# A stage's bias rows written into PSUM by ScalarE, and four spots reordered by halves

## The edit

The biases of v groups 2 to 5 are no longer added by products. Four broadcast loads on the SyncE queue, behind the 18 chunks, bring them as 128x512 tiles (`bias_bc`); ScalarE waits for all four after the gelu of group 0, and writes each into the group's PSUM banks two groups ahead (`preset_v`); TensorE waits for `bias_set` before such a group. The ext work of group 0 (its load, transposes, statistics and products) moves behind the window products, and its products behind those of group 1. At the end of stage 1 the products of the last output group are ordered by half, and the addition, transposes and `hT` of each half follow one another. The output projection of layer 1 is done in two pieces of 256 columns, each with its own addition, transposes and `hT`. A table load of ScalarE in the attention moves behind the eviction of `attT`. SPLIT goes from 2 to 3.

```diff
-WARM = (4, 3)
+WARM = (2, 3)
+
+EXT_AT = 2
+
+PRESET = 2
...
-SPLIT = 2
+SPLIT = 3
...
-            sp.dma_start(x_ext[:], a["x_ext"]).then_inc(x_in[1], DONE)
             for n in range(FIRST):
+                if n == EXT_AT:
+                    sp.dma_start(x_ext[:], a["x_ext"]).then_inc(x_in[1], DONE)
...
+            sp.wait_ge(hi_done, AHEAD)
+            for g in range(PRESET, V_GROUPS):
+                sp.dma_start(bias_bc[:, g - PRESET, :], a["bias_rows"][ROW_V + g].partition_broadcast(P)).then_inc(
+                    bias_bc_in, DONE)
...
+            def preset_v(g):
+
+                bank = 4 + 2 * (g % 2)
+                act.wait_ge(v_gelu, 2 * (g - 1))
+                nc.scalar.activation(ps[:, bank, :], bias_bc[:, g - PRESET, :], ACT.Copy)
+                for j in range(2):
+                    rows = slice(j * EXT, (j + 1) * EXT)
+                    ins = nc.scalar.activation(ps[rows, bank + 1, 0:V_PIECE],
+                                               bias_bc[rows, g - PRESET, j * V_PIECE:(j + 1) * V_PIECE], ACT.Copy)
+                ins.then_inc(bias_set, 1)
...
+                if i == PER_GROUP - 1:
+                    act.wait_ge(ext_sum_mm, 1)
+                    nc.scalar.activation(ext_rstd[:], ps[:, 3, P:P + EXT], ACT.Sqrt, scale=1.0 / D,
+                                         bias=eps[:]).then_inc(std_done, 1)
+                    nc.scalar.preload_act_table(ACT.Gelu)
                 if i and i % PER_GROUP == 0:
                     gelu_v(i // PER_GROUP - 1)
+                    if i == PER_GROUP:
+                        act.wait_ge(bias_bc_in, (V_GROUPS - PRESET) * DONE)
+                    if i // PER_GROUP + 1 < V_GROUPS:
+                        preset_v(i // PER_GROUP + 1)
...
-            def add_products(n_half, whole, n_whole):
+            def evict_hT(k, n_tr, half):
+
+                dve.wait_ge(tr_done, n_tr + half)
+                blocks = slice(half * HALF_BLOCKS, (half + 1) * HALF_BLOCKS)
+                nc.vector.tensor_tensor(
+                    hT[:, blocks, :], ps[:, half, :].rearrange("p (c t) -> p c t", t=P),
+                    gain_cols[:, k - N_FFN0 + 1, blocks].unsqueeze(2).broadcast_to([P, HALF_BLOCKS, P]),
+                    ALU.mult).then_inc(hT_done, 1)
+
+            def add_and_turn(n_half, whole, n_whole, k, n_tr):
...
                     nc.vector.tensor_tensor(x[:, cut], x[:, cut], ps[:, ACC + half, :], ALU.add).then_inc(x_added, 1)
+                    evict_hT(k, n_tr, half)
...
+            def ext_group(g):
+                bank = 5 + 2 * (g % 2)
+                for q in range(PER_GROUP):
+                    mm = ext_products(AT_V + PER_GROUP * g + q, q, bank)
+                    if q == PER_GROUP - 1 and g < PRESET:
+                        mm = ext_bias(g, bank)
+                    mm.then_inc(pe_done, 1)
+
             for g in range(V_GROUPS):
                 bank = 4 + 2 * (g % 2)
-                if g >= 2:
-
-                    pe.wait_ge(v_gelu, 2 * (g - 1))
+                if g >= PRESET:
+
+                    pe.wait_ge(bias_set, g - PRESET + 1)
                 for q in range(PER_GROUP):
                     n = AT_V + PER_GROUP * g + q
                     if n < PER_GROUP and n % 2 == 0:
                         pe.wait_ge(hT_lo_done, n // 2 + 1)
                     win_products(n, q, bank)
                 if g == 0:
+                    turn_ext()
                     pe.wait_ge(own_sum_r_done, 1)
                     pe.wait_ge(bias_lo_done, 1)
+                if g < PRESET:
+                    add_bias(ps[:, bank, :], ROW_V + g, stop=False)
+                if g == 1:
                     pe.wait_ge(hT_ext_done, 1)
-                add_bias(ps[:, bank, :], ROW_V + g)
-                for q in range(PER_GROUP):
-                    mm = ext_products(AT_V + PER_GROUP * g + q, q, bank + 1)
-                    if q == PER_GROUP - 1:
-                        mm = ext_bias(g, bank + 1)
-                    mm.then_inc(pe_done, 1)
+                    ext_group(0)
+                if g:
+                    ext_group(g)
...
+                if i < SG_GROUPS - 1:
+                    for k in range(GROUP_BLOCKS):
+                        for half in range(HALVES):
+                            mm = out_product(k, half)
+                        mm.then_inc(pe_done, 1)
+                else:
+
+                    for k in range(GROUP_BLOCKS):
+                        mm = out_product(k, 0)
+                    mm.then_inc(half_done, 1)
+                    for k in range(GROUP_BLOCKS):
+                        if k == GROUP_BLOCKS - 1:
+                            transposes(x, x_added, 0, 0)
+                        out_product(k, 1).then_inc(pe_done, 1)
...
+            for piece in range(2):
+                for m in range(DC):
+                    n = AT_WO + m
+                    chunk_in(pe, n)
+                    for j in range(COPIES):
+                        at_col = j * QUARTER + piece * PIECE
+                        mm = nc.tensor.matmul(ps[j * OWN:(j + 1) * OWN, WO_BANK[piece], 0:PIECE], attT[:, m, :],
+                                              raw[:, n % RAW, at_col:at_col + PIECE], start=False, stop=m == DC - 1,
+                                              skip_group_check=True)
+                    if piece:
+                        mm.then_inc(pe_done, 1)
+                        if m == DC // 2:
+                            turn_xq(0)
+                if piece == 0:
+                    mm.then_inc(first_piece_mm, 1)
```

More of the change, by code:

```diff
@@ L271, in build @@
         g0 = region(9 * KB)
+        bias_bc, = within(g0, g0 + 9 * KB, ("bias_bc", [P, V_GROUPS - PRESET, HALF], F32))
         gb, = within(g0, g0 + 9 * KB, ("gb", [P, GB, 2, GROUP_DIM], F32))
@@ L303, in half_cut, with piece_cut @@
             return slice(half * HALF, (half + 1) * HALF)
+        PIECE = QUARTER // 2
+        WO_BANK = (OWN_ACC, 2)
+        def piece_cut(piece):
+            return slice(piece * PIECE, (piece + 1) * PIECE)
         own_hT = hT[:, 0:PAIRS, :].rearrange("p c (j t) -> p c j t", t=OWN)
@@ L316, in build @@
         win_done = sem("win_done")
+        bias_bc_in = sem("bias_bc_in")
+        bias_set = sem("bias_set")
+        first_piece_mm = sem("first_piece_mm")
         gain1_in = sem("gain1_in")
@@ L362, in slot_place @@
             return n % UV, n // UV + 1
-        HT_AFTER = {N_FFN0: HALVES, N_MIX1: 2 * HALVES, N_FFN1: 2 * HALVES + 1}
+        HT_AFTER = {N_FFN0: HALVES, N_MIX1: 2 * HALVES, N_FFN1: 2 * HALVES + 2}
         def by_pieces(v, g):
@@ L400, in _ @@
             sp.dma_start(gain[:], a["ffn0"].partition_broadcast(P)).then_inc(gain_in, DONE)
+            sp.wait_ge(bias_set, V_GROUPS - PRESET)
             for i, g in enumerate(GROUP_ORDER):
@@ L588, in _ @@
             norm_root(N_WIN, 1)
-            act.wait_ge(x_in[1], DONE)
-            nc.scalar.activation(h_ext[:], x_ext[:], ACT.Square, accum_out=ext_ssq[:]).then_inc(ext_ssq_done, 1)
             split_hi(0)
@@ L593, in _ @@
             split_hi(1)
[L594 to L597, removed]
+            evict_hT_hi(1)
             split_hi(2)
-            evict_hT_hi(1)
+            act.wait_ge(x_in[1], DONE)
+            nc.scalar.activation(h_ext[:], x_ext[:], ACT.Square, accum_out=ext_ssq[:]).then_inc(ext_ssq_done, 1)
             split_hi(3)
@@ L681, in _ @@
                 nc.scalar.activation(sink_e[:, some], sink_e[:, some], ACT.Exp).then_inc(prob_exp, 1)
-            nc.scalar.preload_act_table(ACT.Sqrt)
             for e in range(2):
@@ L689, in _ @@
                                  ACT.Copy).then_inc(attT_done, 1)
-            act.wait_ge(xq_done, 1)
+            nc.scalar.preload_act_table(ACT.Sqrt)
+            act.wait_ge(xq_done, 2)
             nc.scalar.activation(aq_sb[:], xq[:], ACT.Square, accum_out=ssq[:, N_FFN1, 0:1]).then_inc(xq_ssq_done, 1)
@@ L956, in _ @@
             evict_hT_lo(0)
+            scale_xT(1)
+            split_lo(1)
+            evict_hT_lo(1)
+            split_lo(2)
+            dve.wait_ge(ext_ssq_done, 1)
+            nc.vector.tensor_scalar(diag[:, 0, :], ident[:], ext_ssq[:], None, ALU.mult).then_inc(ext_diag_done, 1)
+            split_lo(3)
             nc.vector.tensor_tensor(own_sum_r[:], ident[:, 0:BIAS_ROWS], ident[:, BIAS_ROWS:2 * BIAS_ROWS],
                                     ALU.add).then_inc(own_sum_r_done, 1)
[L959 to L971, removed]
             dve.wait_ge(bias_hi_done, 1)
@@ L977, in _, with turn_ext @@
             nc.vector.tensor_copy(pair_row[:], pair_at[:]).then_inc(pair_row_done, 1)
+            def turn_ext():
+                dve.wait_ge(std_done, N_EXT + 1)
+                nc.vector.reciprocal(ext_rstd[:], ext_rstd[:]).then_inc(rstd_done, 1)
+                dve.wait_ge(rstd_done, N_EXT + 1)
+                dve.wait_ge(tr_done, HALVES + 1)
+                for c in range(DC):
+                    at_col = c % HALF_BLOCKS * P + c // HALF_BLOCKS * EXT
```

(146 more changed lines are left out.)

2 lines of the change are left out of this document (removed).

## The program it belongs to

```
h = rmsnorm(x); z = gelu(h @ w_in + b_in); u, v = split(z)      # 1024 -> 2 x 3072
v = layernorm(v); sv = w_s (chunk-causal, 8 groups) @ v + b_s
x = x + (u * sv) @ w_out + b_out
x = x + peer(rmsnorm(x))      # q = h @ w_query; top 16 of 16384 experts in each of 8 heads;
                              # sum over 128 experts of gelu(h . u_e) * gate_e * v_e
x = x + attention(rmsnorm(x)) # 16 heads, 4 kv heads, sinks, then @ w_o + b_o
x = x + peer(rmsnorm(x)); y = rmsnorm(x)
```

## The kernel as it stood

| what | us |
|---|---|
| time, median of 3 | 719.68 (719.25 to 719.79) |
| the profiled execution's own time | 718.85 |
| its span, slowest core (4) | 717.1 |
| spans of cores 0, 2, 6 | 716.6, 716.1, 715.9 |
| spans of the odd cores | 654.7 to 656.4 |
| products of the v groups, from the first to the first of the u groups | 12.96 to 75.1 |
| last product of stage 1 | 157.2 |
| first product of the output projection of layer 1 | 526.4 |
| last product of the last slot | 711.1 |

### Profiler output for the unedited kernel

The page is one execution under the profiler, slowest core; times in us unless marked ns, Lnnn a source line. Parts: engine busy times, 40 slices in busy tenths (PEclk is TensorE's granted clock), DMA queues, the critical chain, the costliest instruction groups (busy, mean ns, idle before and its releaser), DMA issues.

```text
span 717.1 us, 7004 instructions; the slowest of 8 cores (654.7 to 717.1 us)
## 1 busy us (share of the span) xinstructions
PE 586.0 (82%) x2072; PEld 280.6 (39%) x2072; DVE 524.2 (73%) x1231; ACT 200.1 (28%) x437; POOL 299.1 (42%) x257
## 2 busy tenths in 40 slices
PE   8999999994999999787787868878986676667665
PEld 4677777773566544232232323223533231101111
DVE  5738799976968788686968778666236879787565
ACT  5637687652031303020020202002132130202001
POOL 0123443323444455364454635446224456535430
PEclk9999999998899999999999999999999798865667
DMA  8999899987999999999999999999996999999995
GB/s 247 338 356 393 332 359 345 346 306 245 421 421 420 422 421 421 420 422 422 420 422 421 423 419 422 421 421 418 420 410 241 423 420 422 421 422 421 420 422 202
DMA packets 43461, 277.68 MB, mean 387 GB/s; under 512 B 5728, under 2 KB 6240, under 8 KB 12320
## 3 DMA queue, kind: packets, MB, share of 16 engines
q0 software_dynamic: 35936, 257.18, 88.0%
q1 hardware_dynamic: 7488, 20.07, 8.5%
HBM read 276.97 MB, written 0.26 MB: 387 GB/s over the span
## 4 chain that ended last, share of the span: by engine, by line
DMA 33%; PE 32%; DVE 20%; issue 8%; ACT 4%; POOL 2%; SPq 0%; DVEq 0%; POOLq 0%; ACTq 0%
DMA uv<-experts,expert 29%; PE ps L1317 9%; DVE gain L915 5%; PE ps L1147 3%; PE ps L1212 3%; PE ps L1176 3%; DMA raw<-pairs,pair_row 3%; PE ps L1149 3%; PE ps L1148 3%; DVE w_lo L740 3%; PE ps L1323 2%; DVE diag L936 2%; PE ps L1255 2%; DMA raw<-stream 1%; ACT w_hi L513 1%
## 5 line engine op out<-in xcount | busy, mean ns | idle before, releaser
L474 POOL DMA_INDIRECT uv<-experts,expert x188 | 225.7, 1201 | 250.7 <-PE ps L1317 140.8
L1317 PE MATMUL ps<-uv,diag 128*128 128x512 f32 x512 | 248.2, 615 | 57.9 <-DVE diag L936 57.3
L915 DVE CUSTOM_DVE_ANT_0 gain<-uv,h_sb 128x1024 f32<-128x1024 f32 x192 | 234.7, 1223 | 57.0 <-DMA uv<-experts,expert 56.8
L1317 PEld LDWEIGHTS ps<-uv,diag 128*128 128x128 f32 x512 | 90.4, 191 | 198.1 <-DVE diag L936 131.3
L565 ACT ACTIVATE act_v<-dot 128x1 f32<-128x1 f32 x192 | 38.9, 202 | 361.2 <-DVE dot L915 361.0
L1323 PE MATMUL ps<-uv,diag 128*64 128x512 f32 x256 | 96.5, 850 | 52.0 <-DVE diag L936 50.8
L452 POOL DMA_INDIRECT raw<-pairs,pair_row x53 | 63.8, 1204 | 136.5 <-PE ps L1176 54.9
L740 DVE TENSOR_TENSOR w_lo<-raw,w_hi 128x1024 fp32r<-128x1024 f32 x72 | 85.0, 1218 | 25.3 <-ACT w_hi L513 24.7
L513 ACT ACTIVATE w_hi<-raw 128x1024 fp32r<-128x1024 f32 x72 | 75.2, 1059 | 34.4 <-PE ps L1149 17.4
L936 DVE TENSOR_SCALAR diag<-ident,act_v,gate 128x128 f32<-128x128 f32 x128 | 45.3, 354 | 34.0 <-ACT act_v L565 34.0
L1323 PEld LDWEIGHTS ps<-uv,diag 128*64 128x64 f32 x256 | 16.1, 171 | 127.3 <-DVE diag L936 123.9
(11 more groups left out here) (225 smaller groups left out, 541.7 us busy)
## 6 DMA issues: line engine op xcount, KB each, us to landing
raw<-stream SPq DMA_DIRECT2D x18, 512.0 KB, 14.5
gb<-ln_gb SPq DMA_DIRECT2D x8, 384.0 KB, 8.8
uv<-experts,expert POOLq DMA_INDIRECT x188, 16.5
keys<-keys SPq DMA_DIRECT2D x2, 1024.0 KB, 9.0
raw<-pairs,pair_row POOLq DMA_INDIRECT x53, 10.6
ws_rows<-ws_rows SPq DMA_DIRECT2D x1, 768.0 KB, 20.9
x_sb<-x_win SPq DMA_DIRECT2D x1, 512.0 KB, 4.2
ws<-ws SPq DMA_DIRECT2D x1, 512.0 KB, 23.3
```

Of the source, the lines that this page charges most:

```text
L474: pool.indirect_dma_start(uv[:, n % UV, :], None, a[f"experts{layer}"], bass.IndirectOffsetOnAxis(expert[:, s:s + 1], 0), bounds_check=EXP ...
L915: nc.vector.tensor_tensor_reduce(gain[:], uv[:, r, 0:D], h[:], 1.0, 0.0, ALU.mult, ALU.add, dot[:, s:s + 1]).then_inc(dot_done, 1)
L1317: mm = nc.tensor.matmul(ps[:, ACC + half, :], diag[:, at_diag, :], uv[:, r, D + half * HALF:D + (half + 1) * HALF], start=s == 0, stop=last)
```

## Forecast, written ahead of the run

TensorE was taken to bound the v groups, where it would now wait for bias tiles, and transfers the end of layer 0. The sum was 719.7 + 15 - 5 = 730 us, range 722 to 736.

## Measured

Slower: a run takes 2.3% more time than it did.

The changed kernel takes 736.48 us (735.11 to 739.81, 4 runs) against 719.73 us for the kernel before. The ratio is 1.0232, with a 95% interval of 1.0195 to 1.0268: slower by 16.8 us. The profiled executions differ by 16.3 us: 735.11 against 718.85 us, spans 733.3 against 717.1 us, the slowest core being core 4 in both.

The account below looks back on a forecast made before the run.

Parts of the forecast that it names:

- +15 us for the v groups: V groups: TensorE's wait for the bias tiles, less the bias products saved, makes them end 15 us later.
- -5 us for the later parts: Parts behind the v groups: end of stage 1 2.3 us, output projection 2.4 us, table load 0.5 us gained.
- the last slots: End of the program: SPLIT gives nothing, VectorE's last diagonal and the last transfer coming within 0.2 us of each other.
- the stall: V groups: tiles queued behind chunk 17 leave TensorE standing still from 35 to about 53 us, 17 to 18 us.
- the 2.6 us saved on bias products: V groups: four groups without bias products of the ext tokens and the window save 2.6 us.
- the 0.8 us at the start: First v groups: the later ext work of group 0 saves some 1.0 us.
- the end of stage 1: End of stage 1: half of hT, additions and transposes is hidden, query products fill the rest; 2.3 us gained.
- layer 1's output projection: Output projection: its pieces hide half of xq, its transposes and hT, with half the first query products ahead; 2.4 us gained.
- The table load taken out of the softmax: Attention, ScalarE: moving the table load gains 0.5 us.
- The other side: V groups: tiles land by 33 us, no stall, 2.6 + 1.0 + 5.2 us saved, 711 us; faster by over 0.2%: chance 0.13.

## Afterwards

### Why the direction was right and the size wrong

The forecast was 730 us, range 722 to 736, against 736.5 us measured.

**The main cause of the loss, as forecast.** The change has ScalarE wait for four bias tiles that the SyncE queue transfers behind its 18 weight chunks, and it lets no v group from the third on begin before. TensorE stood still for 18.1 us, from 34.5 to 52.5 us (the forecast: from 35 to about 53 us), because the tiles landed at 51.2 us. With the same tiles issued ahead of chunk 9, and nothing else changed, the kernel took 719.4 us instead of 736.5 us; with the presets alone undone it took 717.9 us. The cause was to be read ahead in the trace of the kernel before: chunk 16, issued before 19.4 us, reached ScalarE only at 49.7 us, since indirect pair loads shared the rate with it (from 19 to 60 us the SyncE queue moved 7.75 of 14.68 MB). The change added 1.05 MB behind that chunk and put the wait for it on the path at 31 us.

The Trainium skill, page "DMA: Bandwidth & Descriptors", section "Queues, rings and completion order", says that each DMA engine consumes a ring's descriptors in order and takes turns between rings, and that completions may still come out of order. The order and the turns agree with this trace: the tiles, issued behind 18 chunks and beside the pair loads, landed 24.7 us after their issue (median). That completions come out of order is not shown by any run here.

**What failed: the sizes in the sum of +15 us for the v groups and -5 us for the later parts.** The direction and the stall were right. Three terms of the sum were off, all the same way: +15 us left out the clock, -5 us was more than twice too large, and the last slots were put at nothing.

The v groups were to end 15 us later, and ended 17.3 us later (75.1 against 92.4 us). The stall, the 2.6 us saved on bias products and the 0.8 us at the start (forecast 1.0) were right. Missing was the clock: after 18 us of idle time TensorE was granted 0.50, and 0.64 over the first 9 us of work; its products came every 0.43 us instead of 0.23 us, and the first group behind the stall took 12.09 us instead of 9.27 us, 2.8 us more. A long stall costs more than its length.

The reordered ends of stage 1 and of layer 1's output projection, with a table load taken out of the softmax, were to give 5 us, and gave 2.0 us. At the end of stage 1 it was 1.2 us instead of 2.3 us, and 1.2 us in each of the other four kernels too (from the bias product of u group 0 to the first top values 86.3 us before, 85.0 to 85.1 us in all the others). TensorE began query products only 0.1 us after the end of the last product instead of 2.2 us (before, that product started at 157.70 us and ended at 158.1 us), but the four transposes now stand ahead of the last product and push it by 0.45 us, and the other transposes stand between the query products. In layer 1, from the eviction of attT to the first top values it was 16.57 us before and 16.10 us after, 0.5 us instead of 2.4 us. The products of the projection took 7.65 us instead of 7.11 us with two transposes inside; and the sum of squares, which was behind two of the eight query products' blocks, came behind six, so that ScalarE's table load of 1.28 us fell right ahead of the eviction that everything waits for. With the load moved behind it, the path was 0.55 us shorter. The first own scores also took 1.03 us instead of 0.67 us on this core, and that was the clock: it was granted 1.00 from 555 to 556.5 us, 0.80 from there to 557 us, and 0.50 behind that. The other three computing cores of the changed kernel, where the path took 15.74 us, gained 0.8 us. The table load taken out of the softmax gave nothing, not the 0.5 us of the forecast: from the arrival of the last key and value chunk to the first projection product it was 13.39 us before and 13.40 us after. Where the chain of waits went through the load before (1.28 us), it now goes through the transposes of the probabilities (0.92 us) and the residual's second half (0.58 us); no run took either of these away.

The last slots were to be unchanged, and became longer by 0.9 us. SPLIT 3, three last slots gathered in halves instead of two, was to give nothing, since VectorE and the last transfer end together; that it could take something was not seen. TensorE waits longer for the first v half, and then has three slots to do, most often in part at the lower clock. From slot 60's dot product to the first step behind the last product it took 8.8 to 10.6 us with SPLIT 3 on sixteen computing cores (median 9.8), and 9.0 to 9.2 us with SPLIT 2 on seven of eight. The 8.8 us were the one case in which the granted clock was 1.00 over all three slots. In the whole time, SPLIT 2 against SPLIT 3 was 718.72 against 719.42 us, which the runs don't resolve.

Together 2.3 + 3.0 + 0.9 = 6.2 us on core 4, nearly the 6.5 us between 730 and 736.5 us. That they meet so closely is in part luck, since the clock's share differed from core to core.

**The other side.** The forecast gave 711 us for tiles that land in time, without a stall. Even with the tiles moved ahead the kernel only took 719.4 us. Of its own 2.6 us the preset then keeps nothing. Its 1.05 MB delay the chunks: TensorE waited 1.0 to 3.3 us for split chunks and presets on twelve computing cores, 2.9 us on core 4. The kernel without presets had no such waits from 25 to 95 us and took 717.9 us. The 3 us that the reordered ends did not give and the 0.9 us of the last slots are missing here too.

### What to carry to other kernels

Before an operand is loaded instead of computed, find the transfer that will stand just ahead of it in its queue, and see when that one lands, not when it is issued; a queue that is only just ahead of its readers has no room for one more tile. A stall of many microseconds also costs TensorE's clock, so price the first work behind it at the lower level; here 18.1 us of stall cost 2.8 us more. When work is moved to hide a step, look for what else stood behind that step on the other engines, such as a table load, since it moves too.

### What the runs showed of the hardware that was not expected

The granted clock of TensorE was 0.50 while it stood idle, and 0.64 over the 9 us that followed, in which 13 products came 0.43 us apart. Of sixteen computing cores that gathered three last slots in halves, fifteen did their twelve products in one block of 4.14 to 5.39 us, and one, at a granted clock of 1.00, in three blocks of 1.08 us. Where tiles and chunks are in flight together, the arrival of chunks differs from core to core: the eighth chunk of the stream, issued ahead of the tiles, reached ScalarE between 22.5 and 24.3 us over the four computing cores of the three kernels with the tiles ahead of chunk 9, between 22.2 and 23.5 us without tiles, and between 22.0 and 22.2 us in the changed kernel itself. Why was not tested.
